# Projecting two token groups before their norm factors are known

## The diff under test

- **Layout.** x comes as one row of 1024 to 1088 floats per partition and half (`XPARTS`), contiguous, instead of 8 rows of 128 tokens in each of the 128 partitions; the own tokens once more as `xo` for the residual; y goes out in the same manner.
- **U.** The halves of groups 0 and 1 (`UG` = 2, `NU` = 4 halves) are projected as x * norm_g, without the root. `U i`: ScalarE 8 copies of 128x128 with norm_g as scale to `h_hi`, VectorE 8 operations x * norm_g - h_hi to `h_lo`. The roots follow later (`X1`, `XS`, `X2`, now no scaling of x for these halves): k results are multiplied by `x_rs` when they leave PSUM (`out` on VectorE, two operations of 128x128, instead of ScalarE's copy), v results by a per-token scale `x_rt` on ScalarE, which a new step `XT g` makes (PE: two matmuls of one column; ScalarE: Ln, Exp).
- **N, NX.** Passes 2 and 3 need the normalised h of these groups, so it is made behind: `N i` scales x in place on VectorE (8 operations), `NX i` splits it to tile h_hi[2], h_lo[2] (the own group's, unused till then) on ScalarE and GpSimd; `D g` stores it. The second group's NX waits until the first's stores have landed.
- **X1** sums by three adds of 512, 256 and 128 columns with a wait between them, in place of `reduce_sum`.
- **Transfers.** At the head: x0, x1, par, w0; then w1 once x0 is there, w2 once x1 is, w3 to w5 and x2 to x5 each once an earlier one has landed. Six raw buffers for the first tiles, six x buffers, then five. Constants (`consts`), tiles 6 to 9 (`WL`) and the stores of h (`D`) have steps of their own, later than before.
- A Square of ScalarE on ones at the head.

```diff
-RAWS = 4
+RAWS, RAWS0 = 4, 6
+XR = 5
+UG = 2
+NU = 2 * UG
@@ plan
-        x["r"] = s % 3
+        x["r"] = s if s <= XR else (s - XR - 1) % XR
-    start = [("const",), ("X1", 0), ("XS", 0), ("X1", 1), ("X2", 0), ("XS", 1), ("X2", 1), ("W", 0), ("X3", 0), ("X3", 1),
-             ("W", 1), ("W", 2)]
+    start = [("const",), ("U", 0), ("U", 1), ("W", 0), ("W", 1), ("X1", 0), ("X1", 1), ("W", 2)]
+    for g in range(UG):
+        at = 1 if g == 0 else first_of[1]
+        post[at] += [(k, i) for k in ("XS", "X2") for i in (2 * g, 2 * g + 1)] + [("XT", g)]
+    post[2] += [("U", 2), ("U", 3)]
+    post[3] += [("X1", 2), ("X1", 3), ("N", 0), ("NX", 0)]
+    post[4] += [("N", 1), ("NX", 1)]
+    post[first_of[1] + 3] += [("N", 2)]
+    post[first_of[1] + 4] += [("NX", 2), ("N", 3), ("NX", 3)]
-    for v in range(1, own_visit + 1):
+    for v in range(UG, own_visit + 1):
...
+    for v in range(own_visit):
+        post[first_of[v + 1] if v < UG else first_of[v] - 2].append(("D", visits[v][1]))
+    post[first_of[2] + 1].append(("consts",))
+    for i in range(RAWS0, RAWS0 + RAWS):
+        post[first_of[2] + i - RAWS0 + 2].append(("WL", i))
@@ sync
-            dma(x_view(x_raw[r], n), i_x.rearrange("(k p) t -> p k t", p=P)[:, :, x["t0"]:x["t0"] + n]).then_inc(S[f"x_in{r}"], 16)
+            dma(x_raw[r][:, 0:KD * n], i_x[:, KD * x["t0"]:KD * (x["t0"] + n)]).then_inc(S[f"x_in{r}"], 16)
             if k == "const":
                 load_x(0)
+                load_x(1)
                 dma(par[:], i_par).then_inc(S["par_in"], 16)
-                load_x(1)
-                for i in range(RAWS):
+                load_w(0)
+                sp.wait_ge(S["x_in0"], 16)
+                load_w(1)
+                sp.wait_ge(S["x_in1"], 16)
+                load_w(2)
+                for i in range(3, RAWS0):
+                    sp.wait_ge(S[raw_in(i - 3)[0]], 16)
                     load_w(i)
-                load_x(2)
+                for i in range(4):
+                    sp.wait_ge(S[raw_in(i + 2)[0]], 16)
+                    load_x(i + 2)
...
+            elif k in ("X3", "NX"):
+                if s[1] != XR:
+                    load_x(s[1] + XR + (s[1] < XR))
+            elif k == "D" and s[1] < UG:
+                g = s[1]
+                sp.wait_ge(S["n_lo"], 2 * g + 2)
+                for d, t in ((d_hi, h_hi), (d_lo, h_lo)):
+                    dma(d[g].rearrange("p (k t) -> p k t", k=KD), t[2][:, :, 0:OWN].bitcast(F32)).then_inc(S["h_store2"], 16)
-                    dma(o_y[m0 * P:m1 * P, :].rearrange("(m p) t -> p m t", p=P), y_x[:, m0:m1, :]).then_inc(S["y_store"], 16)
+                    dma(o_y[:, m0 * NO:m1 * NO], y_x[:, m0:m1, :].rearrange("p m t -> p (m t)")).then_inc(S["y_store"], 16)
@@ gpsimd
+            elif k == "NX":
...
+                pool.wait_ge(S["n_hi"], s[1] + 1)
+                V.tensor_tensor(h_lo[2][:, :, cols], x_view(x_raw[x["r"]], x["n"]), h_hi[2][:, :, cols], ALU.subtract).then_inc(S["n_lo"], 1)
@@ scalar
+            if k == "const":
+                act.wait_ge(S["zeroed"], 1)
+                A(dp[:, 6, :], ones[:, 0:NCH], ACT.Square)
+            elif k == "U":
...
+                for c in range(KD):
+                    ins = A(h_hi[x["slot"]][:, c, x["off"]:x["off"] + P], x_raw[x["r"]][:, c * P:(c + 1) * P], ACT.Copy, scale=par[:, PN + c:PN + c + 1])
+                ins.then_inc(S["h_hi"], 1)
+            elif k == "XT":
...
+                A(rt, bank(s)[:, 0:2], ACT.Ln, scale=1.0 / D, bias=eps).then_inc(S["xt_ln"], 1)
+                act.wait_ge(S["xt_ln"], g + 1)
+                A(rt, rt, ACT.Exp, scale=-0.5).then_inc(S["xt_rstd"], 1)
+            elif k == "NX":
...
+                act.wait_ge(S["n_norm"], i + 1)
+                if x["g"]:
+                    act.wait_ge(S["h_store2"], 32 * x["g"])
+                A(h_hi[2][:, :, x["off"]:x["off"] + x["n"]], x_view(x_raw[x["r"]], x["n"]), ACT.Copy).then_inc(S["n_hi"], 1)
@@ vector, X1
-                V.reduce_sum(x_sum[i % 2][:, 0:n], x_view(w_raws[1 - i % 2], n).rearrange("p k t -> p t k"), AX).then_inc(S["x_sum"], 1)
+                sq = w_raws[1 - i % 2]
+                link(TT(sq[:, 0:4 * n], sq[:, 0:4 * n], sq[:, 4 * n:8 * n], ALU.add))
+                link(TT(sq[:, 0:2 * n], sq[:, 0:2 * n], sq[:, 2 * n:4 * n], ALU.add))
+                TT(x_sum[i % 2][:, 0:n], sq[:, 0:n], sq[:, n:2 * n], ALU.add).then_inc(S["x_sum"], 1)
+            elif k == "U":
...
+                for c in range(KD):
...
+                    ins = STT(out=h_lo[x["slot"]][:, c, cols], in0=x_raw[x["r"]][:, c * P:(c + 1) * P], scalar=pc(PN, c),
+                              in1=h_hi[x["slot"]][:, c, cols].bitcast(F32), op0=ALU.mult, op1=ALU.subtract)
@@ vector, out of a k product with g < UG
+                    dve.wait_ge(S["x_rstd"], 2 * e["g"] + 2)
+                    for half in range(2):
+                        i0, cols = e["g"] * QI + half * (QI // 2), slice(half * P, (half + 1) * P)
+                        ins = TT(kfar[:, e["c"], :, i0:i0 + QI // 2], ri(z[:, cols]), ri(x_rs(2 * e["g"] + half)[:]), ALU.mult)
+                    ins.then_inc(S["k_first"], 1)
@@ tensor
+            elif k == "XT":
+                g_free(s)
+                for j in range(2):
+                    ins = mm(bank(s)[:, j:j + 1], x_sum[j][:, 0:P], ones[:, 0:1], start=True, stop=True)
+                ins.then_inc(S["g_done"], 1)
```

More of the change, by code:

```diff
@@ L634, in _ @@
                     c = e["c"]
[L635 removed]
+                    sp.wait_ge(*k_out(e["u"]))
                     dma(o_k[c * P:(c + 1) * P, :], knear[:, c, NEAR - OWN:]).then_inc(S["ko_store"], 16)
             elif k == "s0":
+                for ended in w_ended(RAWS0 - 1):
+                    sp.wait_ge(*ended)
+                sp.wait_ge(S["h_lo"], XR + 1)
                 dma(s_mask[:], i_smask).then_inc(S["sm_in"], 16)
```

137 lines of the change are left out of this document (89 added, 48 removed).

## What the kernel has to compute

```python
h = x * rsqrt(mean(x*x, -1) + 1e-6) * norm_g        # 2048 prompt tokens, D = 1024; 8 samples of 8 tokens
z = h @ w_in                                        # 1024 x 4608, split into q k v ga xb gb qc f ic gc
o_a = merged dilated attention(q, k, v) * silu(ga)  # 6 heads of 64
o_b = RG-LRU(conv(xb)) * silu(gb)                   # 384 wide
o_c = rmsnorm(HGRN2(silu(qc), f, ic)) * silu(gc)    # 6 heads, state 128 x 64
y = rmsnorm(x + concat(o_a, o_b, o_c) @ w_out) * final_norm_g
```

## The kernel as it stood

| | us |
|---|---|
| three runs | 755.2, 758.15, 791.34 |
| median | 758.15 |
| profiled execution, its own time | 757.42 |
| its span on the slowest core (core 5) | 755.9 |
| spans of the cores | 746.8 to 755.9 |
| mean granted TensorE clock of the cores | 0.978 to 0.988 of full |

### One profiled run, no edit

How to read it: one execution, slowest core, us unless ns; L and a number is a source line. 1 busy time by engine, 2 the same in 40 slices (tenths; PEclk the granted TensorE clock), 3 DMA queues, 4 the chain that set the end, 5 groups by cost and what they waited for, 6 DMA issues and landing times.

```text
span 755.9 us, 16823 instructions; the slowest of 8 cores (746.8 to 755.9 us)
## 1 busy us (share of the span) xinstructions
PE 696.3 (92%) x5240; PEld 649.9 (86%) x5240; DVE 452.0 (60%) x1016; ACT 368.5 (49%) x803; POOL 182.5 (24%) x214
## 2 busy tenths in 40 slices
PE   0579999999998999999999999889999999999995
PEld 0579999998888899888888888679999999998994
DVE  4545555572644354457457457867767777679734
ACT  3333333333525245655654665854545545457532
POOL 0122222220000210001001001244434335358430
PEclk9999999999999899999999999999999999999998
DMA  7866665645775833414131310337120321202202
GB/s 222 218 194 196 193 196 190 231 119 158 221 213 177 277 94 144 138 35 140 45 129 39 133 39 23 123 154 252 72 112 23 134 88 48 113 23 84 86 1 79
DMA packets 54421, 97.44 MB, mean 129 GB/s; under 512 B 15464, under 2 KB 42368, under 8 KB 49200
## 3 DMA queue, kind: packets, MB, share of 16 engines
q1 hardware_dynamic: 54336, 96.37, 40.3%
HBM read 73.47 MB, written 23.28 MB: 128 GB/s over the span
## 4 chain that ended last, share of the span: by engine, by line
PE 71%; DVE 11%; DMA 6%; ACT 4%; issue 4%; POOL 2%; SPq 1%; DVEq 0%; ACTq 0%; POOLq 0%
PE z L1352 18%; PE z L1354 16%; PE z L1353 16%; DVE x_raw L1051 5%; PE g L1382 3%; DMA w_big<-w 3%; PE g L1412 3%; POOL h_lo L734 2%; PE sc L1439 2%; PE sc L1494 2%; PE o L1516 2%; PE g L1506 1%; PE sc L1423 1%; DMA x_raw<-x 1%; ACT h_hi L818 1%
## 5 line engine op out<-in xcount | busy, mean ns | idle before, releaser
L1352 PE MATMUL z<-h_hi,w_hi 128*128 128x256 f32 (+1 forms) x942 | 280.1, 297 | 14.7 <-DVE h_lo L1058 8.1
L1353 PE MATMUL z<-h_lo,w_hi 128*128 128x256 f32 (+1 forms) x942 | 270.5, 287 | 0.0
L1354 PE MATMUL z<-h_hi,w_lo 128*128 128x256 f32 (+1 forms) x942 | 270.1, 287 | 0.0
L1352 PEld LDWEIGHTS z<-h_hi,w_hi 128*128 128x128 f32 x942 | 183.5, 195 | 23.7 <-issue 20.4
L1353 PEld LDWEIGHTS z<-h_lo,w_hi 128*128 128x128 f32 x942 | 183.6, 195 | 0.2
L1354 PEld LDWEIGHTS z<-h_hi,w_lo 128*128 128x128 f32 x942 | 183.3, 195 | 0.0
L1352 PE MATMUL z<-w_hi,h_hi 128*128 128x384 f32 (+1 forms) x272 | 95.7, 352 | 3.9 <-ACT kfar L852 3.9
L1354 PE MATMUL z<-w_hi,h_lo 128*128 128x384 f32 (+1 forms) x272 | 92.5, 340 | 0.0
L1353 PE MATMUL z<-w_lo,h_hi 128*128 128x384 f32 (+1 forms) x272 | 92.2, 339 | 0.0
L734 POOL TENSOR_TENSOR h_lo<-x_raw,h_hi 128x1024 fp32r<-128x1024 f32 (+1 forms) x15 | 37.9, 2527 | 125.4 <-ACT h_hi L818 125.4
L745 POOL TENSOR_TENSOR l_i<-l_i,l_sq 128x256 f32<-128x256 f32 (+1 forms) x24 | 18.6, 794 | 189.3 <-DVE l_sq L1243 189.3
(11 more groups left out here) (268 smaller groups left out, 1214.9 us busy)
## 6 DMA issues: line engine op xcount, KB each, us to landing
h_hi<-d_hi SPq DMA_DIRECT2D x13, 1024.0 KB, 5.1
h_lo<-d_lo SPq DMA_DIRECT2D x13, 1024.0 KB, 7.8
w_big<-w SPq DMA_DIRECT2D x24, 512.0 KB, 6.5
x_raw<-x SPq DMA_DIRECT2D x15, 512.0 KB, 5.1
d_hi<-h_hi SPq DMA_DIRECT2D x7, 1024.0 KB, 6.9
d_lo<-h_lo SPq DMA_DIRECT2D x7, 1024.0 KB, 9.9
wo_raw<-wo SPq DMA_DIRECT2D x9, 512.0 KB, 3.9
d_v<-v_st SPq DMA_DIRECT2D x16, 192.0 KB
```

Source lines behind the costliest of these rows:

```text
L1352: mm(dst, a_hi, b_hi, start=start, stop=False)
L1353: mm(dst, a_hi, b_lo, start=False, stop=False)
L1354: return mm(dst, a_lo, b_hi, start=False, stop=stop)
```

## Expected

PE, busy 92%, bounds the kernel, so time is won where it stands still. A lead of 13.0 us after group 0 shrinks to 6.5, then 0.6; with 0.3 at the tail, 757.42 - 0.6 - 0.3 = 756.5 us, range 747 to 762.

## On the chip

Change in run time: -0.34%.

| | before | changed |
|---|---|---|
| median of 14 runs each, us | 757.49 | 754.55 |
| ratio, 95% interval | 1 | 0.9966 [0.9954, 0.9977] |
| profiled execution, its own time, us | 757.42 | 753.13 |
| spans of its cores, us | 746.8 to 755.9 | 745.3 to 751.6 |

What follows compares the result with a forecast made beforehand.

Steps and rivals of the forecast that it cites:

- Landing: Head: x0, x1 and par, 1.08 MB at 345 GB/s, are in at 6.6 us; bounds 5.0 and 8.9 us.
- U: Head: ScalarE's copies take 2.4 us a half, VectorE's subtractions 2.2; first product at 15.3 instead of 23.45 us.
- Product 3: Group 0: starts at 29.8 us after PE idles 2.8 us; group 0 ends at 39.9 us, 13.0 us ahead.
- DMA hole: Group 0: the wait for weight tile 5, split from 40.40 us before, goes; staggered loads have it in by some 20 us.
- slow clock: PE slow after idling: 1.8 us behind product 3, 1.4 us each in groups 1 and 2.
- Group 1: Copies hold up XT(1), so product 6 starts at 48.1 instead of 42.8 us; 6.5 us ahead at its end.
- Group 2: The second pair of copies delays XS(6) and the third k product to 75.6 us; 0.6 us ahead is left.
- Later groups: After group 2: the same chain as before; bounds 0, or +-0.3 us each by the faster X1.
- Tail: End of kernel: last stores in longer rows take 0.3 us off; bounds 0 and 1.2 us.
- A: Groups 1 and 2: copies stay in the background, 750.6 us, or 744 if group 1 were free too; chance 0.28.
- B: Group 2: NX(2) waits for group 0's stores; 766 us at twice the slowest landing; chance 0.10.
- C: Head: 512 B rows were no limit; input lands at 8.3 us, head shifts by 1.7, 758.2 us; chance 0.12.

Runs made afterwards that it cites:

- e3: Changed kernel with the small parameters (par) issued ahead of x0 and x1 instead of after them; ratio 0.9938 to the kernel before.
- e5: Changed kernel with one added wait: VectorE starts N(2) only when GpSimd has ended X3(4) and X3(5); ratio 0.9983 to the kernel before.
- e2: Changed kernel reordered: X1(6) ahead of N(2), X1(7) ahead of N(3) and NX(3), which move one product back; ratio 1.0014 to the kernel before.
- e10: Changed kernel with both sums, X1(6) and X1(7), ahead of N(2), then NX(2), N(3), and NX(3) later; ratio 0.9982 to the kernel before.
- e1: Changed kernel with nearly all background copies of groups 0 and 1 left out (N and NX do one column); ratio 0.9896 to the kernel before.
- e12: Changed kernel with both sums ahead of N(2) and with weight tiles 6 to 9 and the constants later; ratio 0.9932 to the kernel before.
- e7: Changed kernel with x read again in rows of 512 B, from the layout before the change; ratio 1.0009 to the kernel before.
- e6: Changed kernel with weight tiles 6 to 9 one per group and the constants one group later; ratio 0.9974 to the kernel before.

## Looking back

### Why the prediction came out, and where its steps missed

The forecast was 756.5 us, 0.9 below the profiled execution's 757.42; the medians differ by 2.9. No change of 2% was right, and the number near it owes something to luck: most of the mechanism held, but several steps did not, and their errors went partly against one another:

- **Landing.** Forecast 6.6 us, measured 9.10 (7.6 to 10.7 over the cores): above even the upper bound of 8.9. Two errors lie in it. The rate of 345 GB/s for rows of 4 KB was read off a window at 12 us; at the head these rows gave 212 to 271 (3 to 7 us). And par was taken as the last 3% of one transfer, where it is what both halves wait for: with par in front, x0 alone let U start at 6.28 us (e3). The 0.5 us that the sum adds for the signal has no row behind it.
- **U** on both engines: 4.78 and 4.53 us for two halves against 4.8 and 4.4. The first product came 2.3 us late by the landing alone. The slow start of PE was taken over from before and did cost the same (the granted clock reads 1.00 there, the spacing of the matmuls shows it): products 0 and 1 took 7.46 us, forecast 7.3.
- **Product 3.** The DMA hole went, and VectorE's split is late next: PE idles 2.94 us, forecast 2.8. The slow clock behind it was worth more: 11.08 us for the two products against 10.1. Group 0 was done at 43.65, 9.3 us ahead instead of 13.0.
- **Group 1.** Forecast a wait of 4.8 us for XT(1), VectorE being held in N(1) by NX(0), and the slow clock again. Neither came: the 16 operations of N(0) and N(1) took 4.29 us, the wait was 0.4 us on core 5 (up to 2.8 on another). Product 6 still started at 47.95, forecast 48.1, but by luck: two errors cancelled, the late group 0 and the absent wait.
- **Group 2.** The step that failed is "a scaling with POOL beside it takes 4.34 instead of 2.2 us". In the earlier trace rows GpSimd began 0.99 us into a run of VectorE, and it was VectorE that lost, one operation of 2.495 us. In group 2 now GpSimd began 0.86 us into one, and it was GpSimd that lost, 5.2 us on two subtractions (on cores 0 and 1 X2(5) went as forecast, and GpSimd lost beside N); the chain from the third k product to the next group was 12.65 us, forecast 9.4. So PE stalled 3.9 us before product 10; the forecast had it stall 4.6 us at XS(6), where it did not wait at all. Product 12 ended at 78.2 us, forecast 79.9, from a group 2 that began at 66.75 instead of 64.9. Which engine loses hardly matters for the sum, as e5 shows by moving the stall to the place where the forecast had it. What was mis-sized is what is left in group 2: 2.3 us on core 5, 1.9 in the median, forecast 0.6.
- **Later groups.** Bounds of 0 to 0.3 each, measured 59.4 us from Ln 8 to Ln 15 against 59.1: held. That ScalarE would wait 1.8 to 4.6 us for a v store behind the held-back tiles was not foreseen; it was hidden here and was not in e2 and e10.
- **Tail.** 0.3 us by forecast, and 0.3 on core 5: the last store landed in 2.8 instead of 3.1 us. In the median of the cores it is 2.6 instead of 3.1. Of the 2.9 us between the medians of the runs, 1.5 are there at Ln 15 and 0.5 are the store; 0.9 are not accounted for, less than cores of one execution differ by.

**The rivals.** A, copies in the background: not as the change was written, since they cost 5.3 us (e1), of which e12 got 2.6 back by order and transfers (2.3 of the 6.6 at Ln 15). B: the wait of NX(2) for a store exists, 2.2 us on core 5, 0.9 to 2.1 on five others, the store landing 11.0 us after its issue (17.6 at worst before 160 us), and PE did not feel it: product 10 waited for X3(5), which GpSimd ended at 66.5. C's number, x and par in at 8.3 us, was nearer than the forecast's, but its reason was wrong: e7 shows that going back to the layout with rows of 512 B costs 2.4 us at the head. The Trainium skill, "DMA: Bandwidth & Descriptors", Specifications, has line rate from 512 B up; in this kernel the measurement differs (156 to 208 GB/s with these rows, 212 to 271 with those of 4 KB), and it decides.

Contention of VectorE and GpSimd was foreseen, but with VectorE as the only loser. The trace has both: two subtractions of GpSimd went from 4.8 to 10.05 us beside N, and VectorE's add of 0.42 us became 2.42 beside NX. The Trainium skill, "SBUF — State Buffer", Who interferes with whom, says that the order of issue, and not the shape of the operation, decides which of the two blocks; that either can be the loser agrees with the trace. But in core 5's group 2 it was decided for a whole run: VectorE operations that began after GpSimd's subtraction still took 0.345 us each and went ahead of it.

### What to carry to other kernels

Background work in an in-order queue is priced by what stands behind it on each engine, not by how idle the engines are: the copies, 8.6 us of VectorE's time in all, cost 5.3 us (e1), and moving two sums ahead of the second pair won 4.4 us at once (e10). Follow a gain to the end of the phase before booking it, since a kernel that runs earlier meets transfers that the slower one missed; the edit worth nothing alone (e6) was worth 2.2 us once the order was right (e12). And ask of the smallest transfer at the head who waits for it: 35 KB in front instead of behind a megabyte gave 1.5 us at the first product.

### What the runs showed of the hardware

- VectorE operations with two inputs, each 0.347 us and overlapping, kept their full speed through 24 in a row, while a GpSimd subtraction that began among them made next to no headway until they ended. In e5 the run was of 8 and the same held (GpSimd 5.93 us for two instead of 4.8, VectorE not slowed). In the earlier trace rows a run of 8 lost 2.1 us to GpSimd instead. All traces here divide in the same way up to 165 us: where the scaling of a half (X2) began after VectorE had idled, by 0.2 us or more, and GpSimd started 0.98 to 1.3 us into it, VectorE lost; where it followed directly on earlier work and GpSimd started 0.85 to 1.44 us into it (or into N), GpSimd was held. The idle time is not the whole rule: in e5 GpSimd came 3.5 us into a run of N that had begun behind 4.9 us of idling, and was held to its end (5.3 us for two). No run set out to test it. The adds with waits between them lost 0.5 to 2.0 us beside GpSimd.
- A one-input reduction of 128x1024 beside the same subtractions took 1.92 us, alone 1.95.
- In the head, at shares of 0.86 to 0.96, a core moved 212 to 271 GB/s with x in contiguous rows of 4 KB and 156 to 208 with x in rows of 512 B (over all runs with rows of 4 KB ahead of par 184 to 295, at shares of 0.86 to 1.07); a share near 1 does not tell the rate.
- 35 KB issued behind 1 MB landed after 7.0 us, ahead of it after 2.2 us (5.5 to 8.6 and 1.7 to 2.4 over the cores).
